# First slab by chunks, a wide product in the first gather, and the second block's gates in three passes

## The diff under test

Opening: `warm(6)` becomes `warm(3)` and `warm(3)` becomes `warm(1)`. `uf` is computed chunk by chunk, both token tiles for each; h is written and split by single chunks, ScalarE's second high half comes behind chunk 2, VectorE's first low half ahead of the modulation. Gather: one 512-column product on the identity between the two halves of `gather0`. Second block: both gates take three passes, in slabs loaded as two halves of 256 columns. The queries' means become one bank of 16 one-column results, one for each token and head; their reciprocal roots, times the logits' factor, go into the logits' copies, one copy for each head, and the gain of the queries is multiplied into that of the keys. `kiwi` and `lru_ri` move ahead of `qi`, and `lru_ri`'s slab is loaded ahead of `qi`'s. The bias rows of the second token tile go into areas of constants and rows and are read back at once when they are written.

```diff
-    p.add("qk_ms", "W" * 5)
-    p.add("qi", "WW", [1], split=1)
-    p.add("lru_ri", "W" * 8, [7])
+    p.add("qk_ms", "WW")
     p.add("kiwi", "W")
-    p.add("gate_a", "WWWW", [1, 3])
+    p.add("lru_ri", "W" * 8, [7])
+    p.add("qi", "WW", [1], split=1)
+    p.add("gate_a", "WWWW", [1, 3], split=2)
...
-        warm(6)
+        warm(3)
         first_normT()
         first_modulation_sum()
-        warm(3)
+        warm(1)
...
+        for k in range(DC):
+            pe.wait_ge(S["h0_split"], k + 1)
             for t in range(TT):
...
+                last = mm3(uf_banks[t][:, :], h_parts(k, t * P, P), w(512 * k, 512), k == 0, k == DC - 1)
...
                 b = open_bank(name, i + half, it)
+                if half and name == "gather0":
+                    wide_products(b, 1)
...
+        for t in range(TT):
+            for h in range(8):
+                last = mm(b[:, 8 * t + h:8 * t + h + 1], sq2[:, h, t * P:(t + 1) * P], ones_mean[:, 0:1],
+                          start=True, stop=True)
...
+        def gate3_slab(name, s, batches, behind=None):
+            w = split_slab(name, s)
+            for g in range(2):
+                b = open_bank(name, batches[g])
+                for f in range(2):
+                    for k in range(DC):
+                        last = mm3(b[:, f * T:(f + 1) * T], w(2048 * g + 256 * k + f * P, P), h2_parts(k),
+                                   k == 0, k == DC - 1)
...
         for s in range(2):
-            feature_major("gate_a", 2 * s, s, hT, DC)
+            gate3_slab("gate_a", s, (2 * s, 2 * s + 1))
...
-        pe.wait_ge(S["qk_ready"], 5)
+        pe.wait_ge(S["qk_ready"], 2)
```

```diff
+        high_half("qi", 0, 0)
...
+        high_half("qi", 0, 1)
...
+        high_half("gate_a", 0, 0)
...
+        high_half("gate_a", 0, 1)
+        high_half("gate_a", 1, 0)
         act.wait_ge(S["mult_in"], 1)
         run(l_t[:, :, :], l_t[:, :, :], ACT.Sqrt).then_inc(S["mult_out"], 1)
+        high_half("gate_a", 1, 1)
         act.wait_ge(S["scan_done"], 1)
+        high_half("gate_b", 0, 0)
...
+        filled(act, "gate_b", GATE_B_AT[1])
+        high_half("gate_b", 1, 1)
...
+        high_half("lru_out", 0, 1)
+        act.wait_ge(S["qk_ready"], 1)
...
+                for d in range(2):
+                    n = 8 * t + 2 * m + d
+                    ins = run(att[t][:, 2 * m + d, 0:seen(t)], work_bank("logits2", 4 * t + m)[:, d * T:d * T + seen(t)],
+                              ACT.Identity, scale=q_scale[:, n:n + 1])
```

```diff
         low("kv", 0)
-        low("qi", 0)
+        low("qi", 0, which=(0,))
+        copied(dve, "qk_ms", 0)
+        link(v.reciprocal(q_scale, q_scale))
+        v.tensor_scalar(q_scale, q_scale, P ** -0.5, None, ALU.mult).then_inc(S["qk_ready"], 1)
+        v.tensor_tensor(gain_qk, col("q_norm_2"), col("k_norm_2"), ALU.mult)
...
+        low("qi", 0, which=(1,))
+        low("gate_a", 0, which=(0,))
...
+        low("gate_a", 0, which=(1,))
         dve.wait_ge(S["mult_out"], 1)
         link(v.tensor_tensor(l_i[:, :, :], l_i[:, :, :], l_t[:, :, :], ALU.mult))
+        low("gate_a", 1)
...
+        filled(dve, "gate_a", 0)
         v.tensor_tensor(u_high[:, :, :], l_ua[:, :, :], l_g[:, :, :], ALU.mult)
+        low("gate_b", 0, which=(0,))
...
+        low("gate_b", 0, which=(1,))
         copied(dve, "wi", 0)
         for t in range(TT):
+            if t:
+                low("gate_b", 1, which=(0,))
...
+        low("gate_b", 1, which=(1,))
```

More of the change, by code:

```diff
@@ L518, in network @@
     xn_flat = xn[:, :, :].rearrange("p t d -> p (t d)")
-    root = [xn_flat[:, 512 * i:512 * i + 512] for i in range(4)] + [tmp[2]]
+    root_k = tmp[2]
     w_o_areas = [AB if len(split_areas(f"w_o{h}", 0)) == 1 else XA for h in range(2)]
@@ L873, in _ @@
                            for i in range(2)])
-        dense("gate_a", w_in2, 2, 4168)
-        dense("gate_b", w_in2, 2, 5192)
+        dense("qi", w_in2, 1, 3584)
+        for name, c0 in (("gate_a", 4168), ("gate_b", 5192)):
+            for s in range(2):
+                dst = ring[slot(name, s)][:, :].rearrange("p (a k n) -> p a k n", a=2, k=8)
+                load(name, s, [(dst[:, a, :, :], k_rows(w_in2, c0 + 512 * s + 256 * a, 256)) for a in range(2)])
         dense("lru_out", dram("w_lru_br_2"), 2)
@@ L1363, in _ @@
         copied(pe, "kv", 0)
[L1364 to L1368, removed]
+        b = open_bank("qk_ms", 0)
+        for t in range(TT):
+            for h in range(8):
+                last = mm(b[:, 8 * t + h:8 * t + h + 1], sq2[:, h, t * P:(t + 1) * P], ones_mean[:, 0:1],
+                          start=True, stop=True)
+        batch(last)
+        b = open_bank("qk_ms", 1)
+        batch(mm(b[:, :], ones_mean[:, :], sqk[:, :], start=True, stop=True))
+        b = open_bank("kiwi", 0)
+        for k in range(DC):
+            last = mm(b[0:72, 0:T], w_kiwi[:, k, :], hT[:, k, :], start=(k == 0), stop=(k == DC - 1))
+        batch(last)
         pe.wait_ge(S["ua_ready"], 1)
@@ L1377, in _ @@
             batch(last)
[L1378 to L1381, removed]
+        feature_major3("qi", 0, 0, h2_parts)
+        def gate3_slab(name, s, batches, behind=None):
[3 more added lines that the diff above has]
+                for f in range(2):
+                    for k in range(DC):
+                        last = mm3(b[:, f * T:(f + 1) * T], w(2048 * g + 256 * k + f * P, P), h2_parts(k),
+                                   k == 0, k == DC - 1)
+                    if behind and f == 0:
+                        behind(2 * g)
+                batch(last)
+                if behind:
+                    behind(2 * g + 1)
         for s in range(2):
-            feature_major("gate_a", 2 * s, s, hT, DC)
+            gate3_slab("gate_a", s, (2 * s, 2 * s + 1))
         copied(pe, "kiwi", 0)
@@ L1886, in _ @@
             act.wait_ge(S["mod_ready"], 1)
[L1887 to L1893, removed]
+            for k in (range(3), range(3, DC))[half]:
+                filled(act, "norm0", k // 2)
+                for dst in (hT[:, k, :], h_high[:, k, :]):
+                    ins = run(dst, bank[k // 2][:, k % 2 * T:(k % 2 + 1) * T], ACT.Identity,
+                              scale=g_mix[:, k:k + 1], bias=modc[:, k:k + 1])
                 ins.then_inc(S["h0_copied"], 1)
@@ L1999, in _, with high_half @@
                       ACT.Square), "q", i)
-        high("qi", 0)
+        def high_half(name, s, half):
+            w = loaded(act, name, s)
+            at, area = halves(name, s)[half]
+            run(area[:, :], w[:, at:at + area.shape[1]], ACT.Copy).then_inc(S["high_ready"], 1)
         filled(act, "kv", 0)
@@ L2004, in _ @@
         copy_out("kv", 1, v2[:, :, :].rearrange("p t n -> p (t n)"))
[L2006 to L2008 removed]
+        high_half("qi", 0, 0)
+        filled(act, "qk_ms", 0)
+        frees(run(q_scale, work_bank("qk_ms", 0)[:, 0:16], ACT.Sqrt, bias=eps_col[:, 0:1]), "qk_ms", 0)
+        filled(act, "qk_ms", 1)
+        frees(run(root_k[:, :], work_bank("qk_ms", 1)[:, :], ACT.Sqrt, bias=eps_col[:, 0:1]), "qk_ms", 1)
+        high_half("qi", 0, 1)
+        filled(act, "kiwi", 0)
+        for d in range(2):
+            run(ki[64 * d:64 * d + 64, :], work_bank("kiwi", 0)[0:64, 0:T], ACT.Copy)
+        frees(run(wi_rows, work_bank("kiwi", 0)[64:72, 0:T], ACT.Copy), "kiwi", 0)
+        high_half("gate_a", 0, 0)
         def ri(i):
```

93 lines of the change are left out of this document (46 added, 47 removed).

## The program it belongs to

```python
# block 1
mod = einsum('bd,dm->bm', silu(c), w_ada) + b_ada          # shift, scale, gate
h = modulate(rms_norm(x, g_norm_mix), shift_m, scale_m)
p = einsum('bsd,dk->bsk', h, w_in)                         # 11 slabs of 512 columns
...
moe_out = expert_choice_moe(h2, w_router, ...)             # 16 experts of 32 tokens each
# block 2
lru_x, lru_gate, q, k, v, qi, ki, wi, gate_a, gate_b = split(rmsnorm(x) @ w_in)
ya = (rg_lru(conv(lru_x)) * gelu(lru_gate)) @ w_lru_br
yb = dsa_attention(rmsnorm(q, q_norm), rmsnorm(k, k_norm), v, qi, ki, wi, rel_bias) @ w_attn_br
x = x + (sigmoid(gate_a) * ya + sigmoid(gate_b) * yb) @ w_out
```

## The kernel as it stood

| | us |
|---|---|
| runs of the kernel | 2667.01, 2665.62, 2667.71 (median 2667.01) |
| profiled execution, own time | 2669.58 |
| its span, first to last instruction | 2667.8 |
| TensorE busy | 2319.9 (87%) |
| VectorE busy | 1345.1 (50%) |
| ScalarE busy | 808.8 (30%) |
| HBM read | 717.68 MB |

### Its profile

The page is one execution under the profiler, slowest core; times in us unless marked ns, Lnnn a source line. Parts: engine busy times, 40 slices in busy tenths (PEclk is TensorE's granted clock), DMA queues, the critical chain, the costliest instruction groups (busy, mean ns, idle before and its releaser), DMA issues.

```text
span 2667.8 us, 34798 instructions
## 1 busy us (share of the span) xinstructions
PE 2319.9 (87%) x14416; PEld 1695.4 (64%) x14416; DVE 1345.1 (50%) x1894; ACT 808.8 (30%) x1141; POOL 22.9 (1%) x41
## 2 busy tenths in 40 slices
PE   6999767666766676689999999999999999999999
PEld 5997222112211222149898998888968888887887
DVE  5865100000000000035687776877687778777776
ACT  3342000000000000024454334434574334345433
POOL 1000000000000000000000000000000000000000
PEclk9999887887788878899999999999999999999999
DMA  9948999999999999985445555555505555552553
GB/s 386 355 171 345 398 428 428 428 428 428 428 428 429 429 429 428 428 353 186 165 144 172 189 189 174 178 191 183 187 5 184 191 176 191 189 178 82 183 189 127
DMA packets 219734, 720.23 MB, mean 270 GB/s; under 512 B 8312, under 2 KB 126088, under 8 KB 191600
## 3 DMA queue, kind: packets, MB, share of 16 engines
q1 hardware_dynamic: 217632, 708.87, 68.6%
q0 software_dynamic: 2000, 9.91, 1.0%
HBM read 717.68 MB, written 3.16 MB: 270 GB/s over the span
## 4 chain that ended last, share of the span: by engine, by line
PE 64%; DMA 30%; DVE 3%; SPq 1%; issue 1%; ACT 1%; POOLq 0%; POOL 0%; DVEq 0%; ACTq 0%
PE bank L1494 12%; DMA AB<-in_w_up_e 8%; PE bank L968 6%; PE bank L1496 6%; PE bank L970 6%; PE bank L969 6%; DMA AB<-in_w_gate_e 5%; DMA AB<-in_w_down_e 5%; PE bank_pair L968 5%; PE bank_pair L969 5%; PE bank_pair L970 5%; DMA HT<-in_w_up_e 4%; DMA HT<-in_w_gate_e 3%; DMA HT<-in_w_down_e 3%; PE bank L1274 2%; PE bank L1039 2%
## 5 line engine op out<-in xcount | busy, mean ns | idle before, releaser
L1496 PEld LDWEIGHTS bank<-HT_r,ring_r 128*128 128x128 f32 x1408 | 265.3, 188 | 62.3
L2665 DVE TENSOR_TENSOR A<-bank,A 128x512 f32<-128x512 f32 x16 | 11.1, 692 | 580.6 <-PE bank L1274 580.6
L1496 PE MATMUL bank<-HT_r,ring_r 128*128 128x256 f32 x1408 | 277.3, 278 | 0.0
L970 PE MATMUL bank<-HT_r,ring_r 128*128 128x256 f32 x904 | 255.9, 283 | 0.0
L2366 DVE TENSOR_TENSOR ring_r<-ring,AB_r 128x2048 fp32r<-128x2048 f32 (+1 forms) x81 | 179.9, 2261 | 51.1 <-ACT AB_r L1855 50.0
L1494 PE MATMUL bank<-HT_r,AB_r 128*128 128x512 f32 x640 | 203.2, 399 | 2.2 <-DVE HT_r L2374 2.2
L1494 PE MATMUL bank<-HT_r,AC_r 128*128 128x512 f32 x640 | 201.0, 395 | 0.0
L2366 DVE TENSOR_TENSOR ring_r<-ring,AC_r 128x2048 fp32r<-128x2048 f32 x66 | 148.4, 2289 | 73.8 <-ACT AC_r L1855 73.7
L2366 DVE TENSOR_TENSOR ring_r<-ring,A_r 128x2048 fp32r<-128x2048 f32 (+1 forms) x80 | 171.6, 2179 | 27.1 <-ACT A_r L1855 27.1
L2092 ACT ACTIVATE XB<-XB 128x256 f32<-128x256 f32 x112 | 46.8, 418 | 436.4 <-DVE XB L2935 320.6
L1274 PE MATMUL bank<-ring,A 128*32 128x512 f32 x768 | 116.2, 732 | 70.6 <-DMA ring<-in_w_up_e 47.6
(11 more groups left out here) (579 smaller groups left out, 4697.1 us busy)
## 6 DMA issues: line engine op xcount, KB each, us to landing
ring<-in_ffn_w_gu SPq DMA_DIRECT2D x88, 1024.0 KB, 6.7
ring<-in_w_gate_e SPq DMA_DIRECT2D x24, 2048.0 KB, 35.8
ring<-in_w_up_e SPq DMA_DIRECT2D x24, 2048.0 KB, 32.2
ring<-in_w_in SPq DMA_DIRECT2D x46, 1024.0 KB, 10.2
ring<-in_w_down_e SPq DMA_DIRECT2D x23, 2048.0 KB, 36.9
ring<-in_ffn_w_down SPq DMA_DIRECT2D x40, 1024.0 KB, 6.2
ring<-in_w_up SPq DMA_DIRECT2D x24, 1024.0 KB, 6.6
A<-in_w_ada SPq DMA_DIRECT2D x17, 1024.0 KB, 11.6
```

The lines of the kernel that those rows point to most:

```text
L970: return mm(out_, lhs[1], rhs[0], start=False, stop=stop, skip_group_check=True)
L1496: last = mm(both[:, 1, :], lows[k - k0], h_high[:, k, :], start=False, stop=(k == DC - 1), skip_group_check=True)
```

## Timing with the edit

Run time stayed within half a per cent, up by 0.18%.

The changed kernel takes 2672.66 us (median of 22 runs, 2665.80 to 2676.32) against 2668.32 of the kernel before in the same session (22 runs, 2664.16 to 2670.17): ratio 1.0018, interval 1.0012 to 1.0023, that is +3.2 to +6.1 us. The forecast was 2670.7 (+3.7), and within 0.2%. The profiled execution took 2672.89 (span 2671.1) against 2669.58 (span 2667.8).

The account below looks back on a forecast made before the run. It took DMA to bound the expert stage, TensorE the second block with VectorE close behind, and a transfer the opening. 0 - 1.35 + 2.7 + 1.3 + 1.0 = +3.65 us gave 2670.7, range 2662 to 2675.5.

Parts of the forecast that it names:

- Part 1: Opening, first slab chunk by chunk: ends some 1.7 us earlier, lost waiting for a `w_ada` transfer; 0, bounds +1 and -1.8.
- Part 2: First expert gather: the added wide product keeps the clock at 2.4 GHz and starts the weight stream earlier; -1.35 us.
- rival E: First gather: the wide product doesn't hold the clock; forecast + 2.0, 2672.8 us; within the forecast's shared chance of 0.50.
- Part 3: Second block, gates in three passes: TensorE's saved 9.2 us turn into a wait while VectorE and the clock add time; +5.0.
- chain: Second block: VectorE's sequence from scan to `lru_out`'s lows ends later; +2.4 to +3.0 us, taken as +2.7.
- pause: Second slab of `lru_out`: half clock after TensorE's 8.7 us wait; +1.3 us, bounds 0 to 1.8.
- one-column products: Queries' means, second block: half clock behind them makes `kiwi` longer, delaying all behind; +1.0 us, bounds 0 and +1.7.
- A: Second block: TensorE stays the bound, VectorE's lows fit in idle time; 2656.5 us, or 2661; chance 0.15.
- B: Whole kernel: VectorE's later chain counts without any price of the clock; 2668.4 us; chance 0.10.
- C: 1263 to 1330: ScalarE's queue is the chain; +7, 2674 us; chance 0.25 including the forecast's far end.
- mutual waits: Second block: each `indexer` of TensorE waits in turn behind ScalarE's late `relu_used`; 2 to 3 us.
- D: Opening: its earlier end counts; 1.7 less than the forecast, 2669.0 us; within the forecast's shared chance of 0.50.

Follow-up runs that it names:

- e3: Kernel before with only the second block changed (three-pass gates, queries' norm in the logits' copies, order); ratio 1.0026 to the kernel before.
- e5: Changed kernel plus 9 wide products right ahead of the second slab of `lru_out`; ratio 1.0025 to the kernel before.
- e10: Changed kernel with ScalarE's first high half of `gate_a` moved behind the sigmoids, its low half likewise; 2670.82 us, ratio 1.0015 to the kernel before.
- e13: e10's move plus both low halves of `lru_out`'s second slab ahead of the bias additions, on the changed kernel; ratio 1.0026 to the kernel before.
- e9: e7 with `kiwi`'s products put between the queries' one-column products; ratio 1.0002 to the kernel before.
- e7: Changed kernel with both gates back in one f32 pass, the rest of the change kept; ratio 1.0010 to the kernel before.
- e14: e13 with the opening of the kernel before and `kiwi`'s products between the one-column products; 2674.30 us, ratio 1.0023 to the kernel before.
- e4: Changed kernel with `kiwi`'s 8 products put in among the 16 one-column products; 2671.89 us, ratio 1.0021 to the kernel before.
- e6: Changed kernel with the first low half of `lru_out`'s second slab ahead of the bias additions on VectorE; ratio 1.0026 to the kernel before.

## Afterwards

### Why the forecast was right

**Part 1, forecast 0.** Right in its reason (the transfer of `w_ada` lands at 65.07 where it landed at 64.93, and 2.4 more us of wait answer to the earlier end). Missed: behind a wait of 2.66 the clock fell, +1.0 in this trace. The forecast counted the price of a fall behind a pause in the second block and did not ask for it here.

**Part 2, forecast -1.35.** About 1.5 in the trace, with the clock at 1.00 from 264 to 276, so rival E is out there. As an average it may be smaller, since a kernel without the wide product can keep the clock in the gather (e3); no time shows it.

**Part 3, forecast +5.0: 2.7 chain, 1.3 pause, 1.0 one-column products.** The block grew by 7.6. TensorE's start of the second slab moved from 103.97 to 110.28 us behind the first mean, by 6.3. Of that 3.4 is the clock (11.25 for 7.85), and the remaining 2.9 the chain, forecast 2.7. One link of that chain is measured by itself: the wait for the last high half of `lru_out`'s first slab, 1.03 us, forecast 1.3. From the slab's start to the norm it is 66.47 for 65.17: +1.30, forecast 1.3, and e5 got it back. The time that TensorE saves turned into waits, 8.42 us at the second slab (forecast 8.7) and 1.88 at the fifth `lru_ri` batch (forecast 1.8). So the chain and the pause were right. One term was mis-sized: the clock behind the one-column products, "so I take +1.0, bounds 0 and +1.7", measured 3.4. The 1.7 priced `kiwi` alone, and `kiwi` lost 1.4 (4.87 for 3.45). The rest was put at nothing: the fall began within the thin products (4.46 for 3.5) and covered the keys' mean (1.92 for 0.9). All eight traces with 16 thin products in a row have a low stretch there. In five it costs 3.4; in the other three (e3, e10, e13) the thin products still run at or near full clock (3.63 to 3.77), the fall comes behind them, and it costs 1.7. So of the values 0 and 1.7 that the prediction held possible, three traces show the second and five neither. The three traces with `kiwi` in between and the three with wide products have none.

What the low stretch is worth is less sure than what it takes. e3, whose stretch is 1.7 shorter, has a block 2.0 shorter than the changed kernel's. But where the clock was kept, the block gained less than the stretch: 1.7 of 3.4 (e9 against e7), 0.7 of 1.7 (e14 against e13), nothing in e4, because ScalarE comes next.

**The agreement of the total is in part luck.** By its parts the forecast was +3.65; by the trace they came to +7.1 at the next norm (+7.6 in the block, 0.5 ahead of it). The measured +4.3 lies near the forecast, and the profiled execution ends at +3.3 only because 3.8 us came back in code that nobody changed.

**The rivals.** A (TensorE stays the bound) is out: the low half started at 1367, not before 1358. B, no clock price, is out as well. C asked for a scan that ends after 1309 through ScalarE's queue: it ended at 1310.2, so the sign given for C was met, and e10 shows ScalarE's high half as 2.0 us of that path. The clock behind the one-column products fell as C has it. C's 2 to 3 us of mutual waits at the indexer do not show: from 1303.38 to the logits at 1345.90 the trace lists no wait of TensorE. C's +7 is what this trace shows at the next norm and lies just outside the interval of the measured ratio (+3.2 to +6.1). D gave no gain.

**Open.** Whether the low stretches that went missing behind the block in the changed kernel's trace, worth 3.8 us, depend on the change. Executions of one kernel spread over up to 10 us, low stretches of 1.5 us and more come and go in code that nobody touched, and twelve kernels with 5 to 11 runs each don't resolve it. The same holds ahead of the block: the traces of e6 and e7 reach the first mean at 1253.85 and 1254.00, the changed kernel's at 1259.27, with the same code up to there. From 246 to 258 us the clock was 1.00 in those two and 0.78 in the changed kernel's. So two traces can be compared within the block, counted from its first mean, but not by where they stand in the whole.

### What to carry to other kernels

A matmul saving on an engine that is not alone on the path is worth only what the other engines leave of it: sum the new work of VectorE and ScalarE by the stretch in which it lands, since an even total (here 17.7 new for 16.2 removed) can hide a move from free time into the chain. Where a change leaves TensorE with a few microseconds of thin products or of waiting, price the half clock for the thin products themselves and for the dense work behind them (here 3.4 us where the forecast had 1.0), also where the wait itself costs nothing. Keeping the clock pays only where TensorE is late; in e4 TensorE then stood for ScalarE and lost the clock there instead.

### What was not expected of the hardware

- Sixteen f32 products with one column, 3.6 us at full clock, went with a fall to 0.50, within them or right behind them, in eight of eight traces; with seven 256-column products among them, in about 6 us, the clock was 1.00 there in three of three.
- At one place, with dense products on either side, waits of 2.4 to 2.7 us were followed by a low clock in six of six traces and waits up to 1.9 us in none of eight.
- One wide product of 0.95 us in the middle of 3.9 us of 32-column products went with a full clock in eleven of eleven traces; without it one of three kept it.
- In the profiled execution low stretches of the unchanged code moved, which is 3.8 us in sum, nearly as much as the whole difference that was to be explained (+4.3).
